# The triangular inverse of a gated DeltaNet layer: five of its levels on compact 32x32 diagonal blocks

### What does this kernel compute?

```python
def gated_delta_rule_chunked(q, k, v, g, beta):   # CHUNK = 64
    qc, kc, vc = _to_chunks(q, n), _to_chunks(k, n), _to_chunks(v, n)
    gc = jnp.cumsum(_to_chunks(g, n), axis=-1)
    decay = jnp.exp(jnp.where(incl, gc[..., :, None] - gc[..., None, :], -jnp.inf))
    L = jnp.where(strict, jnp.einsum('bnhid,bnhjd->bnhij', k_beta, kc) * decay, 0.0)
    rhs = jnp.concatenate([v_beta, k_beta * jnp.exp(gc)[..., None]], axis=-1)
    sol = lax.linalg.triangular_solve(L + eye, rhs, left_side=True, lower=True, unit_diagonal=True)
    u, w = sol[..., :dv], sol[..., dv:]
    attn_intra = jnp.einsum('bnhid,bnhjd->bnhij', qc, kc) * decay
    # scan over chunks: v_new = u - w S; o = (q exp(g)) S + attn v_new; S = S exp(g_last) + k_dec^T v_new

x = x + gdn_mixer(rmsnorm(x, mix_norm_w), ...)  # projections 1024 -> 6176, conv of width 4, silu,
                                               # l2norm, the rule above (16 heads of 128), gate, w_out
x = x + (silu(h @ w_gate) * (h @ w_up)) @ w_down   # h = rmsnorm(x, ffn_norm_w), FFN_HIDDEN = 2816
return rmsnorm(x, final_norm_w)                    # x is 1 x 512 x 1024
```

### Which lines change?

Levels one to five only join blocks inside the 32x32 diagonal blocks of each 128x128 matrix. The changed kernel holds these blocks compactly, 32 columns wide (128 partitions x 32 columns per tile), for both the partial inverse and the partial product. The left operand of each product still has to be a full 128x128 block-diagonal matrix: VectorE transposes the 32x32 blocks with its own transpose (`turn_small`, PSUM to PSUM) and writes them, repeated four times along the columns and multiplied by a 128x128 mask, into `pmat` (`spread`). TensorE then has one product of 32 or 64 columns per tile and level, where it had one of 128 and one of up to 256 columns. Level six is done at full width after a step that widens the blocks (`widen`, `join`), and level seven as before on half the width. The halves are now 16, and the fill plan is adapted: 16 halves with one projection each and 2, 0, 2, 2 and the rest in the windows.

Some work moves with it. The addition of the identity to the 128x128 matrices goes from VectorE to GpSimd, and the eight transposes at the start of a group are gone; ScalarE gathers the diagonal blocks instead (`small_blocks`). ScalarE also takes the first tap of the value convolution and the first copy of the state from VectorE, and its fp32r copy of the full matrix is done beside halves 3 and 4. The key taps of the next group stand beside halves 10 to 13. Some semaphores of the feed-forward part are merged, with no change of its work.

```diff
 SLOTS = 4
-LEVELS = (1, 2, 3, 4, 5, 6, 7)
-NL = len(LEVELS)
-IDENT, INCL, UNSEEN, PAIR = range(4)
+BLOCK = 32
+BLOCKS = P // BLOCK
+LEVELS = (1, 2, 3, 4, 5, 6)
+SMALL = 5
...
 
-HALVES = 2 * NL
+HALVES = 2 * SMALL + 6
+WIDEN, JOIN, LAST = 2 * SMALL, 2 * SMALL + 2, 2 * SMALL + 4
+PRODUCTS = LAST
+TURNS_SMALL = JOIN
+COPIED = [n for n in range(HALVES) if not WIDEN - 2 <= n < WIDEN]
+COPIES = len(COPIED)
 HB = P // 2
 ORDER = [f"half{n}" for n in range(HALVES)] + [f"window{n}" for n in range(5)]
-FILL_FIRST = dict(zip(ORDER, [3, 3] + [2] * 12 + [2, 2, 2, 4, 99]))
-FILL = dict(zip(ORDER, [1] * 14 + [2, 0, 2, 3, 99]))
-FILL_LAST = dict(zip(ORDER, [1, 0] * NL + [0, 0, 1, 0, 0]))
+FILL_FIRST = dict(zip(ORDER, [3, 3] + [2] * 14 + [2, 2, 2, 2, 99]))
...
     tabs = [eye, (row <= col).astype(np.float32), np.where(row < col, 0, NEVER).astype(np.float32),
-            eye - ((col == row + 1) & (row % 2 == 0)).astype(np.float32)]
+            (row // BLOCK == col // BLOCK).astype(np.float32)]
     for lv in LEVELS:
         b = 1 << (lv - 1)
         off = (row // (2 * b) == col // (2 * b)) & ((row // b) % 2 == 1) & ((col // b) % 2 == 0)
         tabs.append(eye - off.astype(np.float32))
-    return np.ascontiguousarray(np.stack(tabs, 1).astype(np.float32).reshape(P, NCONST * P))
+    i, j = row % BLOCK, np.arange(BLOCK)[None, :]
+    eye = (i == j).astype(np.float32)
+    tabs = [np.stack(tabs, 1).reshape(P, NCONST * P), eye, eye - ((j == i + 1) & (i % 2 == 0))]
+    return np.ascontiguousarray(np.concatenate(tabs, 1).astype(np.float32))
...
 
+            def unit_plus_n(g):
+                pool.wait_ge(acomp_done, (g + 1) * BLOCKS)
+                for a in range(2):
+                    nc.gpsimd.tensor_tensor(amat[:, a, :, :], amat[:, a, :, :], over_tiles(IDENT), ALU.add).then_inc(a_done, 1)
...
-                    pe.wait_ge(a_done, g * 2 + a + 1)
-                    if g > 0:
-                        pe.wait_ge(vn_done, g * 2 - 1 + a)
-                    for t in range(NT):
-                        mm = nc.tensor.transpose(b4[a][:, t, :], amat[:, a, t, :], ident)
-                    mm.then_inc(p_done, 1)
-                for n in range(HALVES):
-                    i, a = n // 2, n % 2
-                    fill(f"half{n}")
-                    pe.wait_ge(pm_done, g * HALVES + n + 1)
-                    if i == 0:
-                        pe.wait_ge(ar_done, g * 2 + a + 1)
+                def small_level(n):
+                    lv, a = n // 2, n % 2
+                    pe.wait_ge(pm_done, g * PRODUCTS + n + 1)
+                    if lv == 0:
                         if g > 0:
                             pe.wait_ge(yf_added, g * 2)
                         if g == 1:
                             pe.wait_ge(qterm_done, 1)
-                        if a == 1:
-                            pe.wait_ge(a_chain, g * 2 + 2)
-                            pe.wait_ge(ksq_done, (g + 1) * NT)
                     else:
-                        pe.wait_ge(yr_copied, g * HALVES + n - 1)
-                    if i == 1:
+                        pe.wait_ge(yr_copied, copies(g, n - 2))
+                    if lv == 1:
                         pe.wait_ge(y1_done, g * 2 + a + 1)
-                    if i < NL - 1:
-                        for t in range(NT):
-                            mm = nc.tensor.matmul(b4[a][:, t, :], yr[:, a, t, 1, :], pmat[:, a, t, :],
-                                                  start=True, stop=True)
-                        mm.then_inc(p_done, 1)
-                    lo_half, hi_half = (1 if i == 0 else 0), (1 if i >= NL - 2 else 2)
+                    first, end = (BLOCK if lv == 0 else 0), (BLOCK if lv == SMALL - 1 else 2 * BLOCK)
                     for t in range(NT):
-                        if i == NL - 1:
-                            mm = nc.tensor.matmul(last_level(a)[:, t, :], pmat[:, a, t, 0:HB], yr[:, a, t, 0, HB:P],
-                                                  start=True, stop=True)
-                            continue
-                        dst = yr_bank(a, t)[:, lo_half:hi_half, :].rearrange("p k i -> p (k i)")
-                        src = yr[:, a, t, lo_half:hi_half, :].rearrange("p k i -> p (k i)")
-                        mm = nc.tensor.matmul(dst, pmat[:, a, t, :], src, start=True, stop=True)
+                        mm = nc.tensor.matmul(bank[2 + a][:, t * 2 * BLOCK + first:t * 2 * BLOCK + end], pmat[:, a, t, :],
+                                              yr[:, a, t, 0, first:end], start=True, stop=True)
                     mm.then_inc(yr_done, 1)
+                def widen(n):
+                    a = n % 2
+                    pe.wait_ge(pm_done, g * PRODUCTS + n + 1)
+                    pe.wait_ge(ar_done, g * 2 + a + 1)
+                    for t in range(NT):
+                        mm = nc.tensor.matmul(b4[a][:, t, :], yr[:, a, t, 1, :], pmat[:, a, t, :], start=True, stop=True)
+                    mm.then_inc(p_done, 1)
+                    if a == 0:
+                        pe.wait_ge(a_chain, g * 2 + 2)
+                    else:
+                        pe.wait_ge(ksq_done, (g + 1) * NT)
+                    for t in range(NT):
+                        mm = nc.tensor.matmul(half_tiles(4 + a)[:, t, :], pmat[:, a, t, :], yr[:, a, t, 1, HB:P], start=True, stop=True)
+                    mm.then_inc(yr_done, 1)
+                def join(n):
+                    a = n % 2
+                    pe.wait_ge(pm_done, g * PRODUCTS + n + 1)
+                    pe.wait_ge(yr_copied, copies(g, n - 2))
+                    for t in range(NT):
+                        mm = nc.tensor.matmul(half_tiles(a)[:, t, :], yr[:, a, t, 1, :], pmat[:, a, t, 0:HB], start=True, stop=True)
+                    mm.then_inc(p_done, 1)
+                    pe.wait_ge(y32_done, g * 2 + a + 1)
+                    for t in range(NT):
+                        mm = nc.tensor.matmul(b4[2 + a][:, t, :], pmat[:, a, t, :], yr[:, a, t, 0, :], start=True, stop=True)
+                    mm.then_inc(yr_done, 1)
+                def last_level(n):
+                    a = n % 2
+                    pe.wait_ge(join_made, g * 2 + a + 1)
+                    pe.wait_ge(yr_copied, copies(g, n - 2))
+                    for t in range(NT):
+                        mm = nc.tensor.matmul(half_tiles(4 + a, HB)[:, t, :], pmat[:, a, t, 0:HB], yr[:, a, t, 0, HB:P],
+                                              start=True, stop=True)
+                    mm.then_inc(yr_done, 1)
+                for n in range(HALVES):
+                    fill(f"half{n}")
+                    (small_level if n < WIDEN else widen if n < JOIN else join if n < LAST else last_level)(n)
                     for kind, t in HOP_HALF:
                         if g > 0 and HOP_HALF[kind, t] == n:
                             hop(g - 1, kind, t)
...
 
+            def small_blocks(g):
+                act.wait_ge(a_chain, g * 2 + 2)
+                for r in range(BLOCKS):
+                    rows = slice(r * BLOCK, (r + 1) * BLOCK)
+                    nc.scalar.copy(acomp[rows, :, :, :].rearrange("p a t j -> p (a t) j"),
+                                   amat[rows, :, :, rows].rearrange("p a t j -> p (a t) j")).then_inc(acomp_done, 1)
...
-                    act.wait_ge(a_done, g * 2 + a + 1)
-                    nc.scalar.copy(yr[:, a, :, 1, :], amat[:, a, :, :]).then_inc(ar_done, 1)
                 if is_last:
                     act.preload_act_table_set(SILU_SET)
                 for n in range(HALVES):
-                    i, a = n // 2, n % 2
+                    a = n % 2
                     evac_before(f"half{n}")
-                    lo_half, hi_half = (1 if i == 0 else 0), (1 if i >= NL - 2 else 2)
-                    act.wait_ge(yr_done, g * HALVES + n + 1)
-                    if i == NL - 1:
-                        op = nc.scalar.copy(yr[0:HB, a, :, 0, HB:P], last_level(a))
-                    else:
-                        for hf in range(2):
-                            pair = bank[2 + 2 * a + hf][:, :].rearrange("p (t k i) -> p t k i", k=2, i=P)
-                            op = nc.scalar.copy(yr[:, a, 2 * hf:2 * hf + 2, lo_half:hi_half, :], pair[:, :, lo_half:hi_half, :])
-                    op.then_inc(yr_copied, 1)
                     for kind, t in HOP_HALF:
                         if g > 0 and kind == "z" and HOP_HALF[kind, t] == n:
                             hop(g - 1, kind, t)
+                    if g > 0 and HOP_HALF["s", 0] == n:
+                        first_state(g - 1)
+                    if n in COPIED:
+                        act.wait_ge(yr_done, g * HALVES + n + 1)
+                    if n < 2:
+                        act.wait_ge(small_turned, g * TURNS_SMALL + n + 3)
+                        act.wait_ge(y1_done, g * 2 + a + 1)
+                        nc.scalar.copy(yr[:, a, :, 0, BLOCK:2 * BLOCK], small_pair(a)[:, :, 1, :]).then_inc(yr_copied, 1)
+                    elif n < WIDEN - 2:
```

(134 more changed lines are left out.)

77 lines of the change are left out of this document (41 added, 36 removed).

### What does the profiler show before the change?

How to read it: one execution, slowest core, us unless ns; L and a number is a source line. 1 busy time by engine, 2 the same in 40 slices (tenths; PEclk the granted TensorE clock), 3 DMA queues, 4 the chain that set the end, 5 groups by cost and what they waited for, 6 DMA issues and landing times.

```text
span 470.1 us, 7893 instructions; the slowest of 8 cores (465.9 to 470.1 us)
## 1 busy us (share of the span) xinstructions
PE 457.7 (97%) x2949; PEld 341.8 (73%) x2949; DVE 295.6 (63%) x597; ACT 256.0 (54%) x651; POOL 143.9 (31%) x139
## 2 busy tenths in 40 slices
PE   7999999999999999999999999999999999999996
PEld 7574754788888888888888888888897675333432
DVE  1855585178959987895998789599768743100000
ACT  3845338834784686478468547846956652021111
POOL 1523128144531843453184345318200200000000
PEclk9999999999999999999999999999999999999999
DMA  7968999992311111121111111010409959999980
GB/s 178 357 219 251 347 283 298 330 333 84 114 46 46 45 46 47 45 91 46 45 47 46 45 46 46 0 45 1 180 2 289 326 209 302 332 344 348 346 300 22
DMA packets 10485, 76.72 MB, mean 163 GB/s; under 512 B 1168, under 2 KB 1616, under 8 KB 6992
## 3 DMA queue, kind: packets, MB, share of 16 engines
q1 hardware_dynamic: 10368, 76.18, 48.8%
q10 hardware_dynamic: 80, 0.03, 0.0%
HBM read 75.92 MB, written 0.29 MB: 162 GB/s over the span
## 4 chain that ended last, share of the span: by engine, by line
PE 87%; DMA 6%; DVE 4%; issue 1%; ACT 1%; SPq 1%; DVEq 0%; ACTq 0%
PE bank L708 26%; PE bank L970 9%; PE bank L1111 8%; PE bank L959 8%; DMA big<-in_wide_tiles 4%; PE bank L1132 4%; PE bank L767 3%; PE bank L997 3%; PE bank L884 2%; PE bank L891 2%; DMA xt<-in_x_tiles 2%; PE bank L863 2%; PE bank L752 2%; PE bank L723 2%; PE bank L779 2%; PE bank L983 2%
## 5 line engine op out<-in xcount | busy, mean ns | idle before, releaser
L1323 ACT CAST yr<-bank 128x512 fp32r<-128x512 f32 (+1 forms) x192 | 89.6, 519 | 80.6 <-PE bank L970 80.4
L708 PE MATMUL bank<-h_hi,wlo 128*128 128x512 f32 x192 | 86.3, 449 | 3.4 <-DVE wlo L1437 1.9
L1660 DVE TENSOR_TENSOR pmat<-bank,cst 128x512 fp32r<-128x512 f32 (+1 forms) x112 | 71.8, 643 | 16.4 <-PE bank L970 13.1
L669 POOL CAST whi<-wraw 128x512 fp32r<-128x512 f32 x47 | 37.3, 795 | 130.7 <-PE bank L708 89.4
L708 PE MATMUL bank<-h_hi,whi 128*128 128x512 f32 x192 | 75.7, 394 | 0.0
L708 PE MATMUL bank<-h_lo,whi 128*128 128x512 f32 x192 | 75.2, 392 | 0.0
L959 PEld LDWEIGHTS bank<-pmat,yr 128*128 128x128 f32 x384 | 54.1, 190 | 24.5 <-DVE pmat L1660 12.2
L671 POOL TENSOR_TENSOR wlo<-wraw,whi 128x512 fp32r<-128x512 f32 x47 | 64.0, 1362 | 3.8
L970 PE MATMUL bank<-yr,pmat 128*128 128x256 f32 (+1 forms) x384 | 63.6, 288 | 0.0
L959 PE MATMUL bank<-pmat,yr 128*128 128x128 f32 x384 | 57.3, 271 | 0.7 <-DVE pmat L1660 0.3
L1482 DVE SCALAR_TENSOR_TENSOR va<-raw,cols,va 128x512 f32<-128x512 f32 x48 | 54.4, 1134 | 0.0
(11 more groups left out here) (227 smaller groups left out, 735.0 us busy)
## 6 DMA issues: line engine op xcount, KB each, us to landing
big<-in_wide_tiles SPq DMA_DIRECT2D x6, 2048.0 KB, 18.2
wraw<-in_kv_tiles SPq DMA_DIRECT2D x23, 512.0 KB, 3.3
late<-in_ffn_tiles SPq DMA_DIRECT2D x5, 2048.0 KB, 15.5
big<-in_out_tiles SPq DMA_DIRECT2D x4, 2048.0 KB, 16.2
big<-in_ffn_tiles SPq DMA_DIRECT2D x4, 2048.0 KB, 16.6
late<-in_down_tiles SPq DMA_DIRECT2D x3, 2048.0 KB, 20.6
dcmat<-decay_rows SPq DMA_DIRECT2D x8, 512.0 KB, 3.6
last<-in_ffn_tiles SPq DMA_DIRECT2D x2, 2048.0 KB, 18.5
```

The costliest lines, as they stand in the source:

```text
L669: nc.gpsimd.tensor_copy(whi[slot][:, :, :], src).then_inc(hi_ready, 1)
L708: mm = nc.tensor.matmul(bank[stream_bank(st)][:, :], w[m % RING][:, k % HALF, :], r[:, k, :], start=(k == 0 and j == 0), stop=(k == KD - 1 ...
L1323: op = nc.scalar.copy(yr[:, a, 2 * hf:2 * hf + 2, lo_half:hi_half, :], pair[:, :, lo_half:hi_half, :])
L1660: nc.vector.tensor_tensor(pmat[:, a, :, 0:cut], b4[a][:, :, 0:cut], over_tiles(LEVEL0 + i)[:, :, 0:cut], ALU.mult).then_inc(pm_done, 1)
```

### How long did it take before?

| | before |
|---|---|
| median of 3 runs | 470.94 us (469.49 to 474.12) |
| profiled execution | 471.93 us, span of the slowest core 470.1 us |
| spans of the 8 cores | 465.9 to 470.1 us |
| granted TensorE clock | 0.997 to 1.0 on every core |
| TensorE busy | 457.7 us (97%) |
| TensorE weight loads busy | 341.8 us (73%) |
| VectorE busy | 295.6 us (63%) |
| ScalarE busy | 256.0 us (54%) |
| GpSimd busy | 143.9 us (31%) |

### What did the forecast say?

TensorE and VectorE were taken as both full in middle groups, so relieving TensorE pays only where VectorE has room; +2 to +3 us for six middle groups, near 0 for first and last, about +13 us: 484 us, range 468 to 496.

### What happened to the run time?

Change in run time: +14.5%.

The changed kernel took 538.81 us (median of 4 runs, 537.01 to 543.54), the kernel before 472.53 us beside it: 1.145 times as long, 95% interval 1.131 to 1.160. The profiled execution took 543.54 us. In some executions the cores of one die show a lower granted clock, whatever the kernel (one of the four of the kernel before, at 542.49 us, and most of the runs on a second chip that the last four experiments used), so the ratios leave such executions out, and on the second chip middle groups of cores at clock 1.00 are compared.

The account below looks back on a forecast made before the run.

Parts of the forecast that it names:

- the sum: Whole kernel: +2 to +3 us for each of six middle groups, near 0 for first and last, about +13 us.
- +2 to +3 us for a middle group: Each of six middle groups: levels' added VectorE time, less the state-copy wait, plus 0 to +1 us in the window.
- The prediction's own terms for VectorE: Levels: 128x512 products +1.9 us, twelve block transposes +3.5, two small sums +0.5; narrower first products, value tap, state copy -2.2.
- VectorE has next to no gaps in the levels: Levels of a middle group: VectorE nearly full, so its added work costs +3 to +3.5 us there.
- The forecast of +2 to +2.5 us here: Levels: +3 to +3.5 us of VectorE work, less about 1 us for the vanished wait ahead of the state copy.
- The window: Last masked product to next group's first: added halves, copy, sum, transpose, spread against removed transposes and one projection; 0 to +1 us.
- a small sum: Window's end, before the next group's levels: one of two small VectorE sums, together counted as +0.5 us.
- The strongest way to the other side: Window shrinks with TensorE's load, block transposes hide in VectorE's gaps: 1.5 us saved per middle group, 461 us; faster 0.2.
- Near 0 for the first and the last group: First group moves the wide weights, last has VectorE room: both forecast to change by near 0 us.

Follow-up runs that it names:

- the last four experiments: Second chip: kept-busy changed kernel with shorter head (522.83 us), half spreads and transposes (517.21 us), identity addition on 2 columns (45.9 us/group); kernel before with stall (522.93 us).

### Why was the prediction wrong?

The prediction was slower, 484 us, with a range of 468 to 496; the kernel took 538.8 us. The direction was right, the size was a fifth of what came (+13 us forecast, +66 us measured).

**The main cause.** The change took matmul work off TensorE, and put a longer row of VectorE instructions between its products. TensorE then waits for masked products in every group: between 100 and 430 us of core 1 its products stood idle for them 25.0 us, in waits of up to 1.9 us, where in the kernel before no wait in the groups passed 0.31 us. These waits cost twice. At full clock a middle group takes about 45 to 46 instead of 41.2 us; and behind a wait the granted clock falls to 0.50, the lower of TensorE's two levels, so that four small products that followed one another in 0.35 us take 0.69. A kernel with idle products added (matmuls of ones into a PSUM region that nobody reads, which keep TensorE busy while it would wait), and nothing else changed, took 515.2 us at a clock of 0.98 to 1.0: at least 24 of the 66 us are the clock, at most 42 the longer path.

**The step that failed: the sum was made at full clock.** Its terms were VectorE's durations and counts of matmuls, and the time that TensorE would stand idle behind VectorE was counted as a saving not taken, with no price for what it does to the clock. The kernel before gave no sign: clock 0.997 to 1.0 on all cores, TensorE 97% busy. A stall put into the kernel before shows the price: eight copies by VectorE ahead of a group's first product made TensorE wait 2.31 us, the clock went to 0.50 right behind it, and that group took 45.7 us, where one with the same stall and no fall took 43.0. All products of the levels were 128 to 256 columns wide there, so idle time alone can bring the fall. The Trainium skill, TensorE: Matmul & The Clock Gate, Part 1, says that the throttled state is the default and that activity releases it; the trace agrees, with a clock of 1.00 in the kernel before and 0.50 behind the waits.

**The path at full clock was undersized too.** Forecast were +2 to +3 us for a middle group. With the idle products it took 46.2 us, about 1.1 of them the idle products' own, so about +4 us is left, an estimate. The prediction's own terms for VectorE (+1.9, +3.5, +0.5, -2.2) add up to +3.7 us, not to +3 to +3.5, and six groups at +2 to +3 are 12 to 18 us, of which it took the low end.

**VectorE has next to no gaps in the levels: half right.** In the kernel before, twelve copies of 0.28 us per group, nearly as much as the twelve block transposes of 0.32 us, cost 3 us of 472.9 in all and left the clock at 0.994 or above. So VectorE had some 3 us of room per group. The busy share misled: time in which an instruction is held up by GpSimd counts as busy. In one group of the kernel before, taps of the same shape took 0.73 to 0.74 us where GpSimd was idle and 1.17 to 1.81 us beside it; the six value taps had a mean of 1236 ns, and of 1066 ns with the copies between them. The changed kernel put more than copies there: 25.5 us of VectorE work in levels that had 23.4 us, and waits of 2.6 us (1.3 for the chunk scan's state, 1.1 for the first tap that ScalarE now makes, 0.2 for an evacuation), together the 28.2 us that the levels took against 25.3. The forecast of +2 to +2.5 us here was near. With half of the change's transposes and spreads taken away, and TensorE kept busy, a middle group got 1.8 us shorter and the chain of waits between the first product and the window left VectorE.

**The window: 0 to +1 us forecast, +2.2 us measured.** 1.3 us of this are the head, where the next group starts. The unit block was taken as a small sum; it took 1.37 us instead of 0.28, and the query product ahead of it 0.52 instead of 0.27, since the identity addition, which the change gave to GpSimd, runs at that very time. Without these 1.3 us the window would be +0.9 us, an estimate, inside the forecast. With GpSimd's addition held back until both unit blocks were made, the changed kernel took 528.7 instead of 538.8 us. The Trainium skill, SBUF — State Buffer, section SBUF: two separate sides, says that a VectorE instruction with two SBUF inputs and a GpSimd instruction that reads SBUF take one shared port pair, and that the one that starts first has it for its whole length while the other is blocked; the trace agrees: a sum of 128 columns took 1.29 to 1.37 us beside GpSimd's 128x512 addition, and 0.27 to 0.28 alone. The prediction let the addition leave VectorE and gave it no price on GpSimd.

**The strongest way to the other side** was that the window shrinks with TensorE's load. It did not: work that leaves TensorE where another engine sets the pace becomes idle time, and the narrower products (0.35 to 0.37 us for four, where eight took 0.93) saved nothing that arrived at the end. Its other half, that block transposes hide in VectorE's gaps, was right for some 3 us per group.

**Near 0 for the first and the last group: wrong for both.** Up to the first residual, behind the first group's levels, the cores took 93.7 to 95.8 us before and 95.5 to 104.0 after; the slowest core lost only 0.7 us of its 72 there. The last group took 37.6 us before, 43.4 to 55.9 after, at clocks of 0.88 to 0.60. Most of that is the clock: over the eight cores of the changed kernel its time follows the time at half clock within 0.4 us, 43.4 us with 10.2 us at 0.50 and 55.9 with 44.4, or 0.36 us for each. Drawn on to no time at 0.50 it gives 39.8 us, an estimate, so about 2 us are the path and 4 to 16 the clock.

**What stays open.** How the 66 us split exactly: 24 and 42 are bounds, since the idle products cost time themselves; with their pieces of the chain taken off, it is about 38 for the clock and 28 for the path, an estimate. Whether narrow products also lower the activity that the clock goes by was not tried; 21 of the changed kernel's 83 falls stood close behind no wait of over 1.1 us.

### What carries over to other kernels?

Where TensorE is 97% busy and another engine close behind, taking matmuls away and giving that engine work can cost more than both sums say: price each new wait of TensorE twice, by its length and by the time behind it at half clock. Look at the granted clock first in every comparison; idle products into an unused PSUM region part the clock from the path in one run, up to what they cost themselves. And before an instruction is moved to GpSimd, look what VectorE runs at that time: here an addition that was pushed away from one instruction struck the next, which took 1.29 us instead of 0.27.

### What did the runs show of the hardware?

- A clock of 1.00 fell to 0.50 behind a single TensorE wait of 2.31 us, with wide products before and after it. Of seven such stalls in one core (2.07 to 2.31 us) four brought it down; groups of 43.0 and 45.7 us took turns.
- Once down, the clock could stay at 0.50 for 30 us with TensorE's busy share at 100%; the products there were the narrow ones, with projections of 512 columns between them. In the last group it stayed there for 44 us.
- A VectorE block transpose of 128x128 float32 from PSUM to PSUM took 0.32 us, a spread from 32 to 128 columns per tile (128x512 written) 0.68 us, as long as a product that reads all 512.
- Four products of 64 columns followed one another in 0.35 to 0.37 us, four of 256 columns in 0.53 us: a quarter of the columns, two thirds of the time.
